# Token-minor instead of token-major scratch for the expert weights in PSUM

## The chip, the cores and the metric

The kernel runs on one core of a Trainium2 chip. The metric is device time in microseconds. The kernel before took 2352.15 us (median of three runs, 2347.31 to 2354.18); the profiled execution is one of the three.

## The reference

Two layers of a decoder trunk over 256 tokens of width 1024. Each layer has a mixing block, a cross-attention into a memory, and an expert layer. Only the last is touched here:

```python
def step(ht):                       # peer_ffn, 8 heads, top 16 of 128 x 128 experts
    ...
    e = a * PEER_KEYS + b           # the expert's number from two indices a and b below 128
    g = jax.nn.softmax(cv, axis=-1)
    act = jax.nn.gelu(jnp.einsum('thkd,td->thk', u_tab[e], ht))
    return jnp.einsum('thk,thkd->td', (g * act).astype(ht.dtype), v_tab[e])
```

Each token picks 128 experts (8 heads by 16) out of 16384, each with an index pair (a, b) and a weight g.

## The kernel before, in words

The kernel does not gather experts. It streams both expert tables through the core and computes all 16384 activations for all tokens, then multiplies them by a dense weight that is zero for every expert that a token did not pick. The activations lie in the tile `big` (under the name `experts`): partition b, then 128 rows of a, then 256 tokens.

**The two streams.** A layer first takes 168 pieces of projection weights, then 256 pieces of the table u (the U stream), then 256 pieces of the table v (the V stream). SyncE loads two pieces at a time into `raw` (line 428); ScalarE rounds each to its high part `w_hi` (line 500); GpSimd subtracts to get the low part `w_lo` (line 454; VectorE does one in eight in the second half of the V stream, line 1685). TensorE makes three products of each: lines 1066 to 1068 in the U stream (four groups of three with 256 columns per piece), 1095 to 1097 in the V stream (two groups of three with 512 columns). In the V stream VectorE also computes the low part of each activation row (line 1623), after ScalarE's high part (line 684).

**The dense weights.** They are made on the side in steps of 8 tokens and 64 values of a. There are 32 steps in the second half of the U stream (a from 0 to 63) and 32 in the first half of the V stream (a from 64 to 127), so 128 in the two layers. For one step:

- VectorE, `hot_rows` (line 1593): one-hot rows over b for 8 tokens, `hot_b`.
- VectorE, `hot_weights` (lines 1601 and 1607): one-hot rows over a, times the weight split into three bf16 parts, `hot_w`.
- TensorE, `weights_step` (line 1034): for each of the 8 tokens three matmuls (`PARTS`), with `hot_b` of the token as the loaded operand and 64 columns of `hot_w` moving. They add up in one bank of the PSUM tile `aux`, 128 partitions by 512 float32 values. The last matmul raises `g_full`.
- VectorE, `weigh` (line 1615): multiplies the bank into the activations, in place, and raises `g_out`.

Two banks of `aux` are used in turn (`s`). In program order the 24 matmuls of a step stand in TensorE's queue between two keys of the stream: one step before every second key (the inner loop has 8 pieces, 4 keys and 2 steps). TensorE waits for `g_out`, `hot_b_made` and `hot_w_made` before it; VectorE's `hot_rows` of the next step waits for `g_full`, as `hot_b` is a single buffer.

**The layout.** Before, the 512 values of the bank are ordered token first: token t and value a lie at t*64 + a. So the matmuls of a token write 64 neighbouring values, and `weigh`, which runs over a and then over the 8 tokens, as `experts` is laid out, reads with a step of 64 values.

Of the kernel before, what the change touches and what calls it, by code (L numbers as in the profile page):

```python
# [110 lines left out]
G_TOK = 8  # L111
# [50 lines left out]
def trunk(nc, x, mem, stream, cols, parb, parr, lnrow, zgw, consts, pm, tril, out):  # L162
    ctx = ExitStack()
    with ctx:
# [130 lines left out]
        aux = ctx.enter_context(nc.psum_tensor("aux", [P, 4, COL], F32))  # L295
# [48 lines left out]
        def bank(name):  # L344
            return aux[:, turn[name][0], :]
# [384 lines left out]
        def _(pe_):  # L730
# [19 lines left out]
            with pe_.Fori(0, DEPTH) as layer:  # L750
# [272 lines left out]
                def weights_step(i, s, half):  # L1023


                    pe_.wait_ge(sig["g_out"].sem, layer * (2 * G_STEPS) + i * 2 + (half * G_STEPS + s + 1))

                    pe_.wait_ge(sig["hot_b_made"].sem, layer * (2 * G_STEPS) + i * 2 + (half * G_STEPS + s + 1))

                    pe_.wait_ge(sig["hot_w_made"].sem, layer * (2 * G_STEPS) + i * 2 + (half * G_STEPS + s + 1))  # L1030
                    into = aux[:, s, :].rearrange("p (t a) -> p t a", t=G_TOK)
                    for r in range(G_TOK):
                        for c in range(PARTS):
                            ins = pe_.matmul(into[:, r, :], hot_b[:, r, :], hot_w[s][:, r, c, :],  # L1034
                                             start=(r == 0 and c == 0), stop=(c == PARTS - 1), skip_group_check=True)
                    ins.then_inc(sig["g_full"].sem, 1)
# [6 lines left out]
                for k0, k1 in ((0, SLOTS_AT), (SLOTS_AT, HALF), (HALF, KEYS)):  # L1043
                    if k0 == SLOTS_AT:

                        e.wait("w_ready")
                        transposes("slot_T0", [ab[:, w, t, :, :] for w in range(2) for t in range(T)])
                        transposes("slot_T1", [cv[:, t, :, :] for t in range(T)])
                        e.settle()
                    if k0 == HALF:  # L1050
                        for b in range(4):
                            pe_.wait_ge(drained[b].sem, drained[b].value(layer, drained[b].per))
                        e.settle()
                    with pe_.Fori(0, (k1 - k0) // 4) as i:
                        for r in range(8):
                            q, kh = r // 2, r % 2
                            if kh == 0:
                                if k0 == HALF and q % 2 == 0:
                                    weights_step(i, q // 2, 0)

                                pe_.wait_ge(sig["u_out"].sem, layer * KEYS + i * 4 + (k0 + q + 1))
                            pe_.wait_ge(lo_ready, layer * PIECES + i * 8 + (HELD + PROJ + 2 * k0 + r + 1))
                            for k in range(4):
                                kt = kh * 4 + k
                                wh = w_hi[:, r % SLOTS, k * P:(k + 1) * P]
                                pe_.matmul(acc[:, q, 0:S], wh, h_hi[:, kt, :], start=(kt == 0), stop=False)  # L1066
                                pe_.matmul(acc[:, q, 0:S], wh, h_lo[:, kt, :], start=False, stop=False)  # L1067
                                ins = pe_.matmul(acc[:, q, 0:S], w_lo[:, r % SLOTS, k * P:(k + 1) * P], h_hi[:, kt, :],  # L1068
                                                 start=False, stop=(kt == KD - 1))
                            ins.then_inc(used, 1)  # L1070
# [6 lines left out]
                for k0, k1 in zip((0, HALF) + MEM_AT, (HALF,) + MEM_AT + (KEYS,)):  # L1077
                    if k0 in MEM_AT:
                        e.ahead = 1
                        memory_T(e, MEM_AT.index(k0))  # L1080
                        e.ahead = 0
                    with pe_.Fori(0, (k1 - k0) // 4) as i:
                        for r in range(8):
                            q, dh = r // 2, r % 2
                            if dh == 0:
                                if k0 == 0 and q % 2 == 0:
                                    weights_step(i, q // 2, 1)

                                pe_.wait_ge(sig["eg_ready"].sem, layer * KEYS + i * 4 + (k0 + q + 1))
                            pe_.wait_ge(lo_ready, layer * PIECES + i * 8 + (HELD + PROJ + U_PIECES + 2 * k0 + r + 1))  # L1090
                            slot = r % SLOTS
                            for t in range(T):
                                ts = slice(t * P, (t + 1) * P)
                                dst = acc[:, 2 * t + dh, :]
                                pe_.matmul(dst, eg[:, q % 2, 0, ts], w_hi[:, slot, :], start=False, stop=False)  # L1095
                                pe_.matmul(dst, eg[:, q % 2, 0, ts], w_lo[:, slot, :], start=False, stop=False)  # L1096
                                ins = pe_.matmul(dst, eg[:, q % 2, 1, ts], w_hi[:, slot, :], start=False, stop=False)  # L1097
                            ins.then_inc(used, 1)
# [6 lines left out]
        def _(dve):  # L1105
            V = nc.vector
# [45 lines left out]
            with dve.Fori(0, DEPTH) as layer:  # L1152
# [115 lines left out]
                for i in range(2):  # L1268
                    use = f"raw_T{i}"
                    d.wait_filled(use)  # L1270
                    v = bank(use).rearrange("p (c s) -> p c s", c=2)
# [11 lines left out]
                for br in range(2):  # L1283
                    use = f"kn_T{br}"
                    d.wait_filled(use)
                    v = bank(use).rearrange("p (g s) -> p g s", g=2)
# [238 lines left out]
                for t in range(T):  # L1525
# [6 lines left out]
                    for h in range(PH):  # L1532
                        for f in range(2):
                            v = rs[:, h, f, :]
# [11 lines left out]
                    for h in range(PH):  # L1546
                        v = cand[:, h].rearrange("p i j -> p (i j)")
# [64 lines left out]
                def weigh(i, s, half):  # L1612

                    v = experts[:, half * HALF:(half + 1) * HALF, bass.ds(i * (2 * G_TOK) + s * G_TOK, G_TOK)]
                    V.tensor_tensor(v, v, aux[:, s % 2, :].rearrange("p (t a) -> p a t", t=G_TOK),
                                    ALU.mult).then_inc(sig["g_out"].sem, 1)

                def weighted(i, q):
# [13 lines left out]
                with dve.Fori(0, G_STEPS // 2 - 1) as i:  # L1632
                    for q in range(2):
                        hot_rows(i, q + 1, 0)
                        weigh(i, q, 0)
                        hot_weights(i, q + 2, 0)
                last = G_STEPS // 2 - 1
                hot_rows(last, 1, 0)
                weigh(last, 0, 0)
                hot_weights(0, 0, 1)  # L1640
                hot_rows(0, 0, 1)
                weigh(last, 1, 0)
                hot_weights(0, 1, 1)

# [150 lines left out]
```

## Time and profile before

| | |
|---|---|
| median of 3 runs | 2352.15 us |
| profiled execution | 2352.15 us, span 2350.3 us |
| mean granted TensorE clock | 0.976 |
| TensorE busy | 2214.8 us (94%) |
| GpSimd busy | 1749.7 us (74%) |
| VectorE busy | 1421.2 us (60%) |
| ScalarE busy | 1167.3 us (50%) |
| DMA | 367.12 MB, mean 156 GB/s |

The span is the time from the first to the last instruction of the profiled execution. PE is TensorE's matmuls, PEld its loads of the stationary operand, which overlap them; DVE is VectorE, ACT ScalarE, POOL GpSimd. Matmuls are pipelined, so the duration of one is longer than the time until the next can start: what a matmul costs in a row of many is read from the start times of its neighbours.

### The profile page before, as it was taken

Reading aid. Unit: us, or ns where it says so; the run is one execution under the profiler, and the core shown is the slowest. Engines: PE = TensorE matmul, PEld = TensorE weight load, DVE = VectorE, ACT = ScalarE, POOL = GpSimd, SP = SyncE. Lnnn points to the kernel's source line nnn. Section 1 sums busy time; section 2 is a strip of 40 time slices with the busy share of each in tenths; the row PEclk is TensorE's granted clock in tenths of the full one; section 3 lists DMA queues with packets and bytes.
Section 4 is the critical chain, followed back from the end, with each engine's and each line's share of the span. In section 5 each row is a group of like instructions: output and inputs, shape, how many; then the busy total and the mean of one; then the engine's idle time right before and its main releaser. Section 6 shows DMA issues by size and latency. Waiting matters only on the chain.

```text
span 2350.3 us, 51315 instructions
## 1 busy us (share of the span) xinstructions
PE 2214.8 (94%) x15526; PEld 1951.9 (83%) x15530; DVE 1421.2 (60%) x2318; ACT 1167.3 (50%) x2273; POOL 1749.7 (74%) x1316
## 2 busy tenths in 40 slices
PE   6999979998999999999989998799989999999998
PEld 5887758997999988888868777689979998888887
DVE  4544445997566788733346453479966667886333
ACT  5445554454444445556544455444544444555564
POOL 4745736997877788888867557469977777888886
PEclk9999999999999999999999999999999999999999
DMA  6423423454444455455554234244544444455654
GB/s 236 146 96 109 144 80 126 161 188 137 165 159 159 157 167 166 168 206 188 189 205 151 94 113 143 83 142 167 181 135 161 161 161 157 166 168 173 202 188 151
DMA packets 100517, 367.12 MB, mean 156 GB/s; under 512 B 11472, under 2 KB 11984, under 8 KB 100176
## 3 DMA queue, kind: packets, MB, share of 16 engines
q1 hardware_dynamic: 97040, 353.41, 45.0%
q10 hardware_dynamic: 3392, 12.66, 1.4%
q8 instruction: 42, 0.69, 0.1%
q14 instruction: 43, 0.35, 0.0%
HBM read 364.98 MB, written 1.05 MB: 156 GB/s over the span
## 4 chain that ended last, share of the span: by engine, by line
PE 44%; issue 2%; DVE 2%; POOL 1%; ACT 1%; POOLq 0%; DVEq 0%; ACTq 0%
PE acc L1066 5%; PE acc L1067 5%; PE acc L1068 5%; PE acc L1095 5%; PE acc L1097 5%; PE acc L1096 5%; PE acc L805 3%; PE acc L807 3%; PE acc L806 3%; PE aux L1034 2%; PE aux L767 1%; POOL w_lo L454 1%; PE aux L917 0%; DVE h_lo L1157 0%; PE aux L852 0%
## 5 line engine op out<-in xcount | busy, mean ns | idle before, releaser
L454 POOL TENSOR_TENSOR w_lo<-raw,w_hi 128x512 fp32r<-128x512 f32 x1312 | 1749.5, 1344 | 588.4 <-ACT w_hi L500 483.6
L500 ACT ACTIVATE w_hi<-raw 128x512 fp32r<-128x512 f32 x1344 | 840.9, 628 | 836.2 <-PE acc L1068 430.4
L1066 PE MATMUL acc<-h_hi,w_hi 128*128 128x256 f32 x2048 | 588.8, 287 | 30.8 <-POOL w_lo L454 30.8
L1067 PE MATMUL acc<-h_lo,w_hi 128*128 128x256 f32 x2048 | 581.0, 284 | 0.0
L1068 PE MATMUL acc<-h_hi,w_lo 128*128 128x256 f32 x2048 | 580.6, 284 | 0.0
L1066 PEld LDWEIGHTS acc<-h_hi,w_hi 128*128 128x128 f32 x2048 | 394.5, 193 | 33.7 <-POOL w_lo L454 33.2
L1095 PE MATMUL acc<-w_hi,eg 128*128 128x512 f32 x1024 | 406.2, 397 | 1.2 <-DVE eg L1623 1.2
L1097 PE MATMUL acc<-w_hi,eg 128*128 128x512 f32 x1024 | 399.6, 390 | 0.0
L1096 PE MATMUL acc<-w_lo,eg 128*128 128x512 f32 x1024 | 398.7, 389 | 0.0
L1067 PEld LDWEIGHTS acc<-h_lo,w_hi 128*128 128x128 f32 x2048 | 394.9, 193 | 0.1
L1068 PEld LDWEIGHTS acc<-h_hi,w_lo 128*128 128x128 f32 x2048 | 394.5, 193 | 0.0
L1623 DVE TENSOR_TENSOR eg<-big,eg 128x256 fp32r<-128x256 f32 x256 | 180.5, 705 | 233.8 <-ACT eg L684 232.8
L1593 DVE TENSOR_TENSOR hot_b<-aux,sel 128x1024 bf16<-128x1024 f32 x128 | 156.8, 1225 | 212.9 <-PE aux L1034 188.9
L805 PE MATMUL acc<-w_hi,h_hi 128*128 128x512 f32 x576 | 247.2, 429 | 33.6 <-POOL w_lo L454 25.0
L807 PE MATMUL acc<-w_hi,h_lo 128*128 128x512 f32 x640 | 256.1, 400 | 0.0
L806 PE MATMUL acc<-w_lo,h_hi 128*128 128x512 f32 x576 | 229.7, 399 | 0.0
L1097 PEld LDWEIGHTS acc<-w_hi,eg 128*128 128x128 f32 x1024 | 192.2, 188 | 41.5
L1095 PEld LDWEIGHTS acc<-w_hi,eg 128*128 128x128 f32 x1024 | 192.4, 188 | 39.6 <-POOL w_lo L454 2.0
L1096 PEld LDWEIGHTS acc<-w_lo,eg 128*128 128x128 f32 x1024 | 192.6, 188 | 38.3
L684 ACT ACTIVATE eg<-big 128x256 fp32r (+1 forms) x256 | 106.7, 418 | 207.3 <-PE acc L1097 207.3
L805 PEld LDWEIGHTS acc<-w_hi,h_hi 128*128 128x128 f32 x576 | 111.5, 194 | 65.7 <-issue 31.8
L807 PEld LDWEIGHTS acc<-w_hi,h_lo 128*128 128x128 f32 x640 | 123.9, 194 | 27.8
(229 smaller groups left out, 2247.7 us busy)
## 6 DMA issues: line engine op xcount, KB each, us to landing
raw<-stream_dram SPq DMA_DIRECT2D x672, 512.0 KB, 3.3
big<-parb_dram ACTq DMA_DIRECT2D x2, 2128.0 KB, 9.4
big<-mem_dram ACTq DMA_DIRECT2D x3, 1024.0 KB, 5.3
big<-pm_dram ACTq DMA_DIRECT2D x2, 768.0 KB, 13.1
big<-parr_dram ACTq DMA_DIRECT2D x2, 640.0 KB, 10.7
X<-x_dram ACTq DMA_DIRECT2D x1, 1024.0 KB, 11.9
out_dram<-X SPq DMA_DIRECT2D x1, 1024.0 KB, 4.0
big<-lnrow_dram ACTq DMA_DIRECT2D x2, 256.0 KB, 11.2
```

Of the source, the lines that this page charges most:

```text
L454: nc.gpsimd.tensor_tensor(w_lo[:, k % SLOTS, :], raw[:, k // PER_CHUNK, k % PER_CHUNK, :], w_hi[:, k % SLOTS, :].bitcast(F32), ALU.subtrac ...
L500: nc.scalar.activation(w_hi[:, k % SLOTS, :], raw[:, (k // PER_CHUNK) % RAW, k % PER_CHUNK, :], ACT.Copy).then_inc(hi_ready, 1)
L805: pe_.matmul(dst, r_hi[:, kt, ts], w_hi[:, slot, :], start=(k == 0), stop=False)
L806: pe_.matmul(dst, r_hi[:, kt, ts], w_lo[:, slot, :], start=False, stop=False)
L807: ins = pe_.matmul(dst, r_lo[:, kt, ts], w_hi[:, slot, :], start=False, stop=(k == depth - 1))
L1066: pe_.matmul(acc[:, q, 0:S], wh, h_hi[:, kt, :], start=(kt == 0), stop=False)
L1067: pe_.matmul(acc[:, q, 0:S], wh, h_lo[:, kt, :], start=False, stop=False)
L1068: ins = pe_.matmul(acc[:, q, 0:S], w_lo[:, r % SLOTS, k * P:(k + 1) * P], h_hi[:, kt, :], start=False, stop=(kt == KD - 1))
L1095: pe_.matmul(dst, eg[:, q % 2, 0, ts], w_hi[:, slot, :], start=False, stop=False)
L1096: pe_.matmul(dst, eg[:, q % 2, 0, ts], w_lo[:, slot, :], start=False, stop=False)
L1097: ins = pe_.matmul(dst, eg[:, q % 2, 1, ts], w_hi[:, slot, :], start=False, stop=False)
L1623: V.tensor_tensor(eg[:, q % 2, 1, :], src, eg[:, q % 2, 0, :].bitcast(F32), ALU.subtract).then_inc(sig["eg_ready"].sem, 1)
```

## The change

The bank's order is swapped: token t and value a now lie at a*8 + t. The matmuls of a token write 64 values with a step of 8 (32 bytes), and `weigh` reads the whole bank as 512 neighbouring values, in the order in which it lies. Instructions, their order on each engine, waits and sizes are the same in both kernels; the two access patterns alone differ.

```diff
@@ weights_step (TensorE)
-                    into = aux[:, s, :].rearrange("p (t a) -> p t a", t=G_TOK)
+                    into = aux[:, s, :].rearrange("p (a t) -> p t a", t=G_TOK)
                     for r in range(G_TOK):
                         for c in range(PARTS):
                             ins = pe_.matmul(into[:, r, :], hot_b[:, r, :], hot_w[s][:, r, c, :],
...
@@ weigh (VectorE)
-                    V.tensor_tensor(v, v, aux[:, s % 2, :].rearrange("p (t a) -> p a t", t=G_TOK),
+                    V.tensor_tensor(v, v, aux[:, s % 2, :].rearrange("p (a t) -> p a t", t=G_TOK),
                                     ALU.mult).then_inc(sig["g_out"].sem, 1)
```

## Rows read from the trace of the kernel before

**Rows 1.** Busy time by engine in the stretches with steps, and after.

```profile
core 0: us, PE busy (x) PEld busy (x) DVE busy (x) ACT busy (x) POOL busy (x), PEclk, DMA share, GB/s
592.00:803.00 211.00, 209.85 (x2308) 208.38 (x2308) 133.59 (x128) 99.34 (x196) 166.98 (x130) 1.00 0.48 160
803.00:1000.00 197.00, 196.93 (x1518) 160.27 (x1518) 162.83 (x186) 97.88 (x188) 163.84 (x125) 1.00 0.49 164
1742.00:1958.00 216.00, 216.00 (x2361) 214.62 (x2360) 131.23 (x127) 101.58 (x200) 172.10 (x133) 1.00 0.49 163
1958.00:2160.00 202.00, 200.78 (x1553) 164.12 (x1553) 165.06 (x189) 100.96 (x194) 167.91 (x127) 1.00 0.49 164
```

**Rows 2.** All waits of TensorE's matmuls, then of its loads, 592 to 1000.

```profile
PE acc L1076 <- ACT big L655: 1.2, 1, 1.2
...
PEld aux L1034 <- issue: 8.1, 31, 0.3
```

**Rows 3.** The chain that ended last, second layer, 1742 to 1958.

```profile
by line: PE acc L1066 30.6%; PE acc L1067 29.4%; PE acc L1068 29.4%; PE aux L1034 10.6%
```

**Rows 4.** Line 1034: instructions, duration ns min/median/max, first and last start.

```profile
L1034 PE MATMUL aux<-hot_w,hot_b x1536: 190/193/203, 592.2 to 2153.5; 128*128 128x64 bf16 x192
L1034 PE MATMUL aux<-sel,hot_b x1536: 193/193/203, 598.7 to 2159.8; 128*128 128x64 bf16 x192
```

**Rows 5.** Timeline of TensorE in the U stream: start, us, instruction.

```profile
696.82 0.28 PE L1068 MATMUL acc<-h_hi,w_lo 128*128 128x256 f32 x1
696.95 0.87 PE L1034 MATMUL aux<-hot_w,hot_b 128*128 128x64 bf16 x24
697.65 0.36 PE L1066 MATMUL acc<-h_hi,w_hi 128*128 128x256 f32 x1
697.86 0.28 PE L1067 MATMUL acc<-h_lo,w_hi 128*128 128x256 f32 x1
697.97 0.28 PE L1068 MATMUL acc<-h_hi,w_lo 128*128 128x256 f32 x1
...
703.49 0.87 PE L1034 MATMUL aux<-sel,hot_b 128*128 128x64 bf16 x24
```

**Rows 6.** Timeline of TensorE in the mixing block, eight transposes of float32.

```profile
1280.86 1.03 PE L767 MATMUL aux<-cst,big 128*128 128x128 f32 x8
1281.65 0.48 PE L805 MATMUL acc<-w_hi,h_hi 128*128 128x512 f32 x1
1281.96 0.39 PE L806 MATMUL acc<-w_lo,h_hi 128*128 128x512 f32 x1
1282.19 0.39 PE L807 MATMUL acc<-w_hi,h_lo 128*128 128x512 f32 x1
```

**Rows 7.** Timeline of VectorE, one step of the U stream, then one of the V stream.

```profile
704.51 1.23 DVE L1593 TENSOR_TENSOR hot_b<-aux,sel 128x1024 bf16<-128x1024 f32 x1 [2.21 <-PE aux L1034]
...
886.43 1.23 DVE L1593 TENSOR_TENSOR hot_b<-aux,sel 128x1024 bf16<-128x1024 f32 x1 [0.83 <-PE aux L1034]
```

**Rows 8.** Lines 1615, 1685 and 1601 on VectorE: duration ns min/median/max.

```profile
L1615 DVE TENSOR_TENSOR big<-big,aux x128: 675/677/689, 595.0 to 2160.0; 128x512 f32 x120, 128x512 f32<-128x512 f32 x8
...
L1685 DVE TENSOR_TENSOR w_lo<-raw,w_hi x32: 676/679/681, 1011.5 to 2338.5; 128x512 fp32r<-128x512 f32 x32
...
L1601 DVE TENSOR_TENSOR sel<-aux,sel x128: 679/684/691, 576.9 to 2149.6; 128x512 bf16<-128x512 f32 x128
```

**Rows 9.** Who waited for line 1034 (us, times).

```profile
  DVE hot_b L1593: 188.9, 124
  DVE big L1615: 5.1, 2
```

## The prediction

> **What bounds the kernel now.** I read the busy time by stretches first, since the changed lines run only in four stretches of the span: the second half of the U stream and the first half of the V stream, in each of two layers. There TensorE is busy 209.85 of 211, 196.93 of 197, 216.00 of 216 and 200.78 of 202 us, at a granted clock of 1.00, which is the upper level of 2.4 GHz; VectorE is busy 61 to 83% and GpSimd 79 to 83% [rows 1]. A busy TensorE is not proof, as its matmuls' ends are modelled, so the waits come second: in the 408 us from 592 to 1000 its matmuls waited 1.2 us for another engine, once, at the change from one stream to the other, and the loads of line 1034 waited 8.1 us for nothing that the trace shows, in 31 places [rows 2]. Third, the chain of the second layer's U stretch holds TensorE's four lines and nothing else, 10.6% of it line 1034 [rows 3]. So here the end is set by TensorE's own queue, and whatever lengthens or shortens one of its instructions goes one to one into the time. VectorE is the one that waits: 188.9 us in 124 places for line 1034 [rows 9].
>
> **The size of the block that is changed.** There are 2 x 1536 = 3072 matmuls of 64 columns on line 1034 [rows 4], 24 in each of 128 steps. Their duration of 193 ns is latency, not cost. The cost comes from start times: a step begins at 696.95, the second matmul behind it starts at 697.86, and these large matmuls follow each other at 0.12 us (697.86 to 697.97, 0.12 on average over the stream), so the block costs 697.86 - 696.95 - 0.12 = 0.79 us, 33 ns per matmul [rows 5]. A check by the period: from 696.95 to 703.49 are 6.54 us, less 48 matmuls of 0.12 us, which is 5.76, leaves 0.78. At 2.4 GHz one column per cycle takes 64 / 2.4 = 26.7 ns, 0.64 us per step, so four fifths of the block is columns, and the rest fixed. All steps together are 128 x 0.79 = 101 us, 4.3% of the span. That is the whole sum on which the TensorE part of the change can act.
>
> **VectorE's part: the read of the bank becomes contiguous.** Now it is read with a step of 64 values, 512 values in 677 ns (median of 128). The same operation with the same number of values, both inputs contiguous, takes 679 ns (line 1685), and line 1601, of the same length, 684 ns [rows 8]. So the step costs nothing today, and removing it gives nothing: 0 ns x 128. If it gave something all the same, the price is bounded: VectorE sits idle for 2.21 us in each step of the U stream and 0.83 us in each of the V stream, waiting for line 1034 itself [rows 7], so a shorter `weigh` only lengthens that wait. At the end of a half nothing overlaps it, which is at most 2 x 2 instructions; even a saving of a fifth of 677 ns there is 0.5 us. I take 0.
>
> **TensorE's part: the write of 64 values now steps by 8 values (32 bytes).** No matmul of this kernel writes PSUM with a step, so no row prices it, and I bound it. From below: if the bank takes a stepped value as fast as a neighbouring one, nothing changes; the only reason for a gain would be the fixed part of the block, and no row links that to the output's order. At the very least the columns stay: 0.79 - 0.64 = 0.15 us per step could go, 19 us in all, which I hold for a bound and no more. From above: the slowest stepped access to this very bank that the trace shows is `weigh`'s own read, 677 ns for 512 values, 1.32 ns per value [rows 8]. At that pace a matmul takes 84.6 ns, 57.9 more than 26.7, and 3072 of them 178 us more. The nearest row between them is of TensorE itself: eight transposes of float32 write 128 columns each, from 1280.86 to the second matmul behind them at 1281.96, less 0.23, which leaves 0.87 us, or 0.85 ns per column, two cycles [rows 6]. It shows a write at half the pace of lines 1034 and 1066, though there it is the operand's type that sets it. I take two cycles per value for the stepped write: adding into a bank is a read and a write of each place, at 2.4 GHz this is by far the fastest access in the trace, every stepped access that I can see is three times slower (1.32 against 0.42 ns per value), and nothing in the rows vouches that a stepped one keeps up. So 26.7 ns more per matmul, 24 x 26.7 = 0.64 us per step, 128 x 0.64 = 82 us.
>
> The Trainium skill ("PSUM — Partial Sum Buffer", Specifications) says that PSUM is fetched in lines of 8 bytes and that any non-contiguous pattern slows matmuls significantly; "Advanced Engine Details and Errata", PSUM Cachelines, adds that every two consecutive elements should be contiguous for best throughput. By that rule two float32 values share a line now and none do after the change, which is twice the accesses, the same 82 us; no run here shows it yet, and VectorE's stepped read at 677 against 679 ns shows that the rule, if it holds, does not reach VectorE.
>
> **Does anything hide the 82 us?** No engine but TensorE is late in these stretches. If a block lasts 1.43 instead of 0.79 us, ScalarE, GpSimd and the loads get 0.64 us to run ahead, but they are already ahead: TensorE waits for none of them there [rows 2], and their buffers hold four pieces, so nothing gained is carried further. VectorE's cycle shifts with `g_full` by the same 0.64 us and the next step comes 0.64 us later, so its 0.83 us of slack in the V stream stays [rows 7]. The 8.1 us per layer ahead of the loads may stay or change by a few us; I count none.
>
> **The sum.** Profiled execution 2352.15 us (2350.3 of span and 1.85 around it), which is also the median: 2352.15 + 82 + 0 = 2434 us.
>
> **The rivals.**
>
> The write keeps up (the other side). If TensorE's output port writes any address per cycle, the block stays at 0.79 us and the kernel at 2352 us; not slower. For it: VectorE's stepped read costs nothing [rows 8], and a bank addressed value by value need not know of neighbours. Against it: VectorE goes at 1.32 ns per value and TensorE at 0.42, so the first says little about the second. The point from which it decides: any stepped write under 0.5 ns per value hides in the fixed part, about 33 ns per matmul.
>
> The write is slower than two cycles. If all stepped values fall where a third or fourth cycle is needed (step 32 bytes is 8 values, so every write of a matmul hits the same place in a wider row), the price goes to 1.32 ns per value: 2352 + 178 = 2530 us. For it: nothing but the bound. Against it: the transposes' two cycles are the slowest pace by TensorE's own hand at which 128 columns go out.
>
> VectorE gains and it counts. `weigh` gets shorter and TensorE's steps start earlier. It needs a step that waits for VectorE, and the matmuls have no such wait [rows 2]; only the 8.1 us of unexplained wait before the loads, 16.2 in both layers, could be a semaphore of VectorE that arrives late. If all of it went: 2336 us. The `weigh` whose `g_out` a step waits for ended long before, so I hold it for unlikely.
>
> **How the numbers follow.** Two cycles per value, 2434 us (own range 2400 to 2445): 0.50. Slower than that, 2445 to 2530: 0.10. A small cost, 2360 to 2400: 0.04. Write keeps up, 2352: 0.32. A gain: 0.04. A measurement of this kernel can tell about 0.3%, 7 us, from no change. So slower 0.64, same 0.32, faster 0.04. The range from 2346 to 2445 leaves out the slowest case and most of the gain, together about 0.13.
>
> **What the profile after would show.** In the U stream the start of a step to the second matmul behind it: 0.91 us now; 1.55 by the forecast, 0.91 if the write keeps up, about 2.3 by the slowest. The period between steps: 6.54 now, 7.18 by the forecast. The duration of line 1034 may stay or grow. `weigh` should read 677 to 684 ns, and VectorE's idle time before line 1593 should stay about 2.2 us or grow in the U stream. The lines 1066 to 1068 and 1095 to 1097 keep their pace outside the steps. The prediction is wrong if the period stays at 6.54, if the granted clock leaves 1.00 in the four stretches, or if TensorE begins to wait for VectorE.

## The result and the profile after

The changed kernel takes 2434.18 us (median of four runs, 2433.69 to 2434.85), the kernel before 2351.24 us in its four. The ratio is 1.0354 with a 95% interval of 1.0336 to 1.0372: 83 us slower, where 82 were forecast.

First the head of the changed kernel's page, then its matmuls of line 1034 and VectorE's read on line 1615 (number, duration in ns min/median/max, first and last start):

```profile
span 2430.8 us, 51319 instructions
PE 2295.4 (94%) x15530; PEld 2032.3 (84%) x15530; DVE 1419.0 (58%) x2318; ACT 1167.6 (48%) x2273; POOL 1747.7 (72%) x1316
...
L1034 PE MATMUL aux<-hot_w,hot_b x1536: 217/247/247, 591.8 to 2233.2; 128*128 128x64 bf16 x192
L1034 PE MATMUL aux<-sel,hot_b x1536: 229/247/247, 598.9 to 2240.1; 128*128 128x64 bf16 x192
...
L1615 DVE TENSOR_TENSOR big<-big,aux x128: 677/678/687, 594.6 to 2240.4; 128x512 f32 x120, 128x512 f32<-128x512 f32 x8
```

TensorE is busy for 80.6 us more, and the span is 80.5 us longer; no other engine's busy time moves by more than 2.2 us. The same 3072 matmuls last 247 ns instead of 193 [rows 4]. VectorE's read takes 678 ns instead of 677 [rows 8].

Second, what a matmul costs, again read from starts. The timeline of TensorE in the U stream of the changed kernel (start, us, instruction):

```profile
692.02 1.51 PE L1034 MATMUL aux<-hot_w,hot_b 128*128 128x64 bf16 x24
693.35 0.36 PE L1066 MATMUL acc<-h_hi,w_hi 128*128 128x256 f32 x1
693.55 0.28 PE L1067 MATMUL acc<-h_lo,w_hi 128*128 128x256 f32 x1
...
699.18 1.51 PE L1034 MATMUL aux<-sel,hot_b 128*128 128x64 bf16 x24
```

From 692.02 to 693.55, less 0.12, the block costs 1.41 us, against 0.79 [rows 5]: 26 ns more for each of 24 matmuls. The period is 7.16 us against 6.54, so the 0.62 us of a block appear whole in the period. Over the 128 steps that is 128 x 0.62 = 79 us of the 80.5 by which the spans differ.

Third, whether anything hid or added to it. Busy time by stretches in the changed kernel (the stretches with steps are longer), then all waits of its matmuls and loads from 592 to 1040, then the chain of the second layer's U stretch:

```profile
592.00:826.00 234.00, 233.01 (x2340) 230.68 (x2338) 135.99 (x131) 99.81 (x197) 166.46 (x130) 1.00 0.45 148
826.00:1024.00 198.00, 198.00 (x1380) 164.41 (x1379) 151.23 (x173) 90.71 (x174) 151.79 (x115) 1.00 0.45 148
...
PE acc L1076 <- ACT big L655: 1.0, 1, 1.0
...
PEld aux L1034 <- issue: 8.1, 31, 0.3
...
by line: PE acc L1066 27.8%; PE acc L1068 27.0%; PE acc L1067 27.0%; PE aux L1034 18.2%
```

TensorE is busy through the stretches at a granted clock of 1.00, waits for as little as before [rows 1, 2], and line 1034 holds 18.2% of the chain instead of 10.6% [rows 3]. VectorE only waits longer (line 1593's idle time in the brackets; then its groups of 128, with busy time, mean ns and idle time, before and after):

```profile
693.70 1.23 DVE L1593 TENSOR_TENSOR hot_b<-aux,sel 128x1024 bf16<-128x1024 f32 x1 [2.86 <-PE aux L1034]
...
886.69 1.23 DVE L1593 TENSOR_TENSOR hot_b<-aux,sel 128x1024 bf16<-128x1024 f32 x1 [1.47 <-PE aux L1034]
...
L1593 DVE TENSOR_TENSOR hot_b<-aux,sel 128x1024 bf16<-128x1024 f32 x128 | 156.8, 1225 | 212.9 <-PE aux L1034 188.9 <-ACT big L655 23.9
...
L1593 DVE TENSOR_TENSOR hot_b<-aux,sel 128x1024 bf16<-128x1024 f32 x128 | 156.8, 1225 | 292.0 <-PE aux L1034 291.9
```

That is 2.86 us in the U stream and 1.47 in the V stream, against 2.21 and 0.83 [rows 7]: 0.65 and 0.64 us more. Over all 128 steps the idle time before line 1593 goes from 212.9 to 292.0 us, 0.62 us more per step, which is what the block grew by.

### The profile page after: what moved, and what is told of

The parts are those of the page before. It is cut to its first block, busy times and chain, and to the rows that moved or that the text cites. A ratio compares the mean times of both kernels' runs of the same rounds, so it can differ in the third digit from the quotient of the medians.

```text
span 2430.8 us, 51319 instructions
## 1 busy us (share of the span) xinstructions
PE 2295.4 (94%) x15530; PEld 2032.3 (84%) x15530; DVE 1419.0 (58%) x2318; ACT 1167.6 (48%) x2273; POOL 1747.7 (72%) x1316
## 4 chain that ended last, share of the span: by engine, by line
PE 44%; issue 2%; DVE 2%; POOL 1%; ACT 1%; POOLq 0%; DVEq 0%; ACTq 0%
PE acc L1066 5%; PE acc L1068 5%; PE acc L1067 5%; PE acc L1095 5%; PE acc L1097 5%; PE acc L1096 5%; PE aux L1034 4%; PE acc L805 3%; PE acc L807 3%; PE acc L806 3%; PE aux L767 1%; POOL w_lo L454 1%; PE aux L917 0%; PE aux L852 0%; DVE h_lo L1157 0%
## 5 line engine op out<-in xcount | busy, mean ns | idle before, releaser
L1593 DVE TENSOR_TENSOR hot_b<-aux,sel 128x1024 bf16<-128x1024 f32 x128 | 156.8, 1225 | 292.0 <-PE aux L1034 291.9
```

## The experiments

The time matched, but a match does not show the reasons: that the write alone pays, that it is two cycles per value, what makes it two, and that nothing is hidden. Nine kernels test these one by one. The edits are against the kernel before, except where it is said. They ran beside it on the same chips, where it had medians of 2353.37, 2353.93 and 2354.18 us in the three groups of runs; a ratio is to the one of its own group.

**Half of the change: the read alone.**

```diff
-                    V.tensor_tensor(v, v, aux[:, s % 2, :].rearrange("p (t a) -> p a t", t=G_TOK),
+                    V.tensor_tensor(v, v, aux[:, s % 2, :].rearrange("p (a t) -> p a t", t=G_TOK),
```

> The kernel before with VectorE's half of the change alone: weigh reads the bank as 512 neighbouring values, TensorE still writes token first (so the weights reach the wrong activations; the time is what is read). Theory (the cost is TensorE's write alone): 2352 us within 5, line 1615 at 677 ns, line 1034 at 193 ns. Rival (the contiguous read gives something back, or costs by itself): off 2352 by 8 us or more either way, and line 1615 off 677 ns.

Measured: 2353.52 us, ratio 1.0005 (0.9993 to 1.0017). VectorE's line 1615 and TensorE's line 1034 by their groups, with the read alone:

```profile
L1615 DVE TENSOR_TENSOR big<-big,aux 128x512 f32 x120 | 81.2, 677 | 0.0
...
L1034 PE MATMUL aux<-hot_w,hot_b x1536: 190/193/203, 588.2 to 2149.5; 128*128 128x64 bf16 x192
```

The contiguous read gives VectorE not one nanosecond: a median of 677 before [rows 8], a mean of 677 here.

**The other half: the write alone.**

```diff
-                    into = aux[:, s, :].rearrange("p (t a) -> p t a", t=G_TOK)
+                    into = aux[:, s, :].rearrange("p (a t) -> p t a", t=G_TOK)
```

> The kernel before with TensorE's half alone: the matmuls write with a step of 8 values, weigh still reads with a step of 64 (weights land in the wrong places). Theory: 2434 us within 5, block of 24 matmuls 0.63 us longer. Rival (write and read together make the cost): clearly under 2430 us.

Measured: 2432.53 us, ratio 1.0340 (1.0317 to 1.0363). TensorE with the write alone:

```profile
642.59 1.51 PE L1034 MATMUL aux<-sel,hot_b 128*128 128x64 bf16 x24
643.91 0.36 PE L1066 MATMUL acc<-h_hi,w_hi 128*128 128x256 f32 x1
644.12 0.28 PE L1067 MATMUL acc<-h_lo,w_hi 128*128 128x256 f32 x1
```

From 642.59 to 644.12, less 0.12, is 1.41 us, as in the changed kernel. The whole cost is in this line.

**A step of 2 values instead of 8.** Line 1615 reads the bank in the new order too (not shown), with one more dimension.

```diff
-                    into = aux[:, s, :].rearrange("p (t a) -> p t a", t=G_TOK)
+                    into = aux[:, s, :].rearrange("p (q a t) -> p q t a", q=G_TOK // 2, t=2)
...
-                            ins = pe_.matmul(into[:, r, :], hot_b[:, r, :], hot_w[s][:, r, c, :],
+                            ins = pe_.matmul(into[:, r // 2, r % 2, :], hot_b[:, r, :], hot_w[s][:, r, c, :],
```

> The bank holds four groups of 128 values, in each a lies at a*2 + t for two tokens: the matmuls write with a step of 2 values (8 bytes) instead of 8, and weigh reads accordingly; the result is whole. Theory (two neighbouring values share an access, and any step breaks that): the same 2434 us as with a step of 8. Rival (the cost grows with the step, or comes from step 8 hitting one place of a wider row): between 2352 and 2415 us.

Measured: 2433.06 us, ratio 1.0344 (1.0319 to 1.0369); the step of 8 had 1.0354. TensorE's block with a step of 2 costs 1.40 us, the changed kernel's to 0.01 us:

```profile
641.62 1.51 PE L1034 MATMUL aux<-hot_w,hot_b 128*128 128x64 bf16 x24
642.94 0.36 PE L1066 MATMUL acc<-h_hi,w_hi 128*128 128x256 f32 x1
643.14 0.28 PE L1067 MATMUL acc<-h_lo,w_hi 128*128 128x256 f32 x1
```

Steps of 8 and of 32 bytes cost the same. So the rival in which a step of 32 bytes hits one place of a wider row has nothing to stand on.

**Runs of two neighbouring values.** The matmul writes two values of a, skips 14, writes two. Line 1615 reads in the same order (not shown), with one more dimension.

```diff
-                    into = aux[:, s, :].rearrange("p (t a) -> p t a", t=G_TOK)
+                    into = aux[:, s, :].rearrange("p (h t k) -> p t h k", t=G_TOK, k=2)
...
-                            ins = pe_.matmul(into[:, r, :], hot_b[:, r, :], hot_w[s][:, r, c, :],
+                            ins = pe_.matmul(into[:, r, :, :], hot_b[:, r, :], hot_w[s][:, r, c, :].rearrange("p (h k) -> p h k", k=2),
```

> The matmuls write in runs of two neighbouring values, the next run 16 values on (a pair of a's, then the tokens, then the pairs); the result is whole. Theory (an access takes an aligned pair of values): no cost, 2352 us within 5, line 1034 at 193 ns. Rival (any non-contiguous pattern is slow): 2434 us.

Measured: 2355.28 us, ratio 1.0004 (0.9993 to 1.0016). TensorE with runs of two:

```profile
L1034 PE MATMUL aux<-sel,hot_b x1536: 193/193/203, 596.0 to 2163.9; 128*128 128x64 bf16 x192
...
641.85 0.87 PE L1034 MATMUL aux<-hot_w,hot_b 128*128 128x64 bf16 x24
642.56 0.36 PE L1066 MATMUL acc<-h_hi,w_hi 128*128 128x256 f32 x1
642.76 0.28 PE L1067 MATMUL acc<-h_lo,w_hi 128*128 128x256 f32 x1
```

This pattern is far from contiguous and costs nothing: its values come in neighbouring twos. The Trainium skill says of PSUM both that any non-contiguous pattern slows matmuls significantly ("PSUM — Partial Sum Buffer", Specifications) and that every two consecutive elements should be contiguous for best throughput ("Advanced Engine Details and Errata", PSUM Cachelines). This run bears out the second and contradicts the first: 193 ns and 2355 us.

**The same runs, on and off the 8-byte boundary.** The two kernels differ in one value of offset: the line with a minus is that of the even starts, the line with a plus that of the odd ones. Both leave the last two values of a out of each matmul, so that the shifted one fits the bank; otherwise both are the kernel with runs of two.

```diff
-                    into = aux[:, s, 0:496].rearrange("p (h t k) -> p t h k", t=G_TOK, k=2)
+                    into = aux[:, s, 1:497].rearrange("p (h t k) -> p t h k", t=G_TOK, k=2)
```

> As the runs of two, but only 62 of the 64 columns of each matmul (31 runs; the last two values of a are left out, so the bank keeps old values there): the twin of the next run. Theory: 2346 to 2352 us, since 62 columns at 2.4 GHz are 0.8 ns shorter each, at most 2.6 us over 3072.

> The same 31 runs of two values, but every run begins one value later, so that no run lies in an aligned pair of 8 bytes (62 of 64 columns; the rest of the bank keeps old values). Theory of aligned pairs: each value needs an access of its own again, about 26 ns more per matmul, 2425 to 2434 us. Rival (it is enough that two values written one after the other are neighbours): the same as with even starts, about 2350 us.

Measured: 2350.24 us with even starts (ratio 0.9985, 0.9972 to 0.9999) and 2429.20 us with odd starts (1.0319, 1.0284 to 1.0354). TensorE with even starts, then with odd starts:

```profile
641.73 0.85 PE L1034 MATMUL aux<-hot_w,hot_b 128*128 128x62 bf16 x24
642.42 0.36 PE L1066 MATMUL acc<-h_hi,w_hi 128*128 128x256 f32 x1
642.62 0.28 PE L1067 MATMUL acc<-h_lo,w_hi 128*128 128x256 f32 x1
```

```profile
642.41 1.47 PE L1034 MATMUL aux<-sel,hot_b 128*128 128x62 bf16 x24
643.69 0.36 PE L1066 MATMUL acc<-h_hi,w_hi 128*128 128x256 f32 x1
643.89 0.28 PE L1067 MATMUL acc<-h_lo,w_hi 128*128 128x256 f32 x1
```

The blocks cost 0.77 and 1.36 us. Neighbouring values that lie in two different pairs of 8 bytes cost as much as values far apart: 79 us in all, and 62 columns by one more cycle are 3072 x 62 / 2.4 = 79 us. So two values go in one cycle each only where they fill an aligned pair of 8 bytes. That the bank takes such a pair in one access, and any other value in an access of its own, is the picture that fits this; the runs show the times and not the accesses.

**Overwriting instead of adding.** Against the changed kernel:

```diff
-                                             start=(r == 0 and c == 0), stop=(c == PARTS - 1), skip_group_check=True)
+                                             start=True, stop=True, skip_group_check=True)
```

> The changed kernel (step of 8) with every matmul of line 1034 marked as first of its group, so that it overwrites and adds to nothing (the sum over parts and, where groups share a bank, older values are lost from the result). Theory of read and write (the second cycle is the read that adding needs): the cost falls away, near 2352 us. Rival (each access takes its cycle whether it adds or not): 2434 us.

Measured: 2431.95 us, ratio 1.0336 (1.0304 to 1.0368), with line 1034 at 247 ns and a block of 1.41 us (645.60 to 647.13, less 0.12):

```profile
645.60 1.51 PE L1034 MATMUL aux<-hot_w,hot_b 128*128 128x64 bf16 x24
646.92 0.36 PE L1066 MATMUL acc<-h_hi,w_hi 128*128 128x256 f32 x1
647.13 0.28 PE L1067 MATMUL acc<-h_lo,w_hi 128*128 128x256 f32 x1
```

Marking each matmul as one that overwrites changes nothing in the time. This speaks against the picture in which the read that adding needs is the second cycle; whether the bank reads in any case, these runs can't tell.

**Transposes with a step.** The float32 transposes that fill a bank in fours (about nine in ten of the 458 recorded on line 767) write with a step of 4 values:

```diff
-                        ins = pe_.transpose(bank(use)[:, at:at + rows], src, ident[0:rows, 0:rows])
+                        to = bank(use)[:, at:at + rows] if len(sources) < 4 or rows < P else bank(use).rearrange("p (c b) -> p b c", b=4)[:, at // P, :]
+                        ins = pe_.transpose(to, src, ident[0:rows, 0:rows])
```

> The kernel before, but the float32 transposes of line 767 that fill a bank in fours write their 128 columns with a step of 4 values (the readers are unchanged, so rows reach the wrong places). They go at two cycles per column already. Theory (the step limits a bank to one value in two cycles): no cost, 2352 us within 7, eight of them still 0.87 us. Rival (the step doubles whatever the matmul takes): about 0.85 us more per eight, roughly 350 transposes, 35 to 40 us more where TensorE is on the path, 2380 to 2392 us.

Measured: 2353.09 us, ratio 1.0006 (0.9992 to 1.0019). TensorE with stepped transposes (the kernel has a line more, so 767 is 768 and 807 is 808):

```profile
1275.91 1.03 PE L768 MATMUL aux<-cst,big 128*128 128x128 f32 x8
1276.70 0.48 PE L806 MATMUL acc<-w_hi,h_hi 128*128 128x512 f32 x1
1277.02 0.39 PE L807 MATMUL acc<-w_lo,h_hi 128*128 128x512 f32 x1
1277.25 0.40 PE L808 MATMUL acc<-w_hi,h_lo 128*128 128x512 f32 x1
```

1277.02 - 1275.91 - 0.23 is 0.88 us for eight, against 0.87 [rows 6]. A step of 4 values lies between the 2 and the 8 that cost a bf16 matmul a second cycle per column, and it is free on a transpose that takes two cycles per column already. So the step does not add a cycle to whatever the instruction takes; it sets a pace of two cycles per value, and hurts what would be faster.

**The step in one of the two banks.**

```diff
-                    into = aux[:, s, :].rearrange("p (t a) -> p t a", t=G_TOK)
+                    into = aux[:, s, :].rearrange("p (a t) -> p t a" if s else "p (t a) -> p t a", t=G_TOK)
...
-                    V.tensor_tensor(v, v, aux[:, s % 2, :].rearrange("p (t a) -> p a t", t=G_TOK),
+                    V.tensor_tensor(v, v, aux[:, s % 2, :].rearrange("p (a t) -> p a t" if s % 2 else "p (t a) -> p a t", t=G_TOK),
```

> The step of 8 in one of the two banks alone, so in every second of the 128 steps; the result is whole. Theory (each longer block goes one to one into the time, as nothing of it is hidden): half of the difference, 2352 + 41 = 2393 us within 6, with periods in the U stream of 6.54 and 7.17 us in turn from one block's end to the next's. Rival (what runs ahead in a long block is given back in the next short one): clearly under 2385 us.

Measured: 2392.00 us, ratio 1.0158 (1.0141 to 1.0174), 38 us over the kernel before, where 41 were expected with a tolerance of 6 (half of the whole change's 80.5 us of span is 40). TensorE's blocks in turn:

```profile
644.49 0.87 PE L1034 MATMUL aux<-hot_w,hot_b 128*128 128x64 bf16 x24
...
651.04 1.51 PE L1034 MATMUL aux<-sel,hot_b 128*128 128x64 bf16 x24
...
658.20 0.87 PE L1034 MATMUL aux<-hot_w,hot_b 128*128 128x64 bf16 x24
...
664.75 1.51 PE L1034 MATMUL aux<-sel,hot_b 128*128 128x64 bf16 x24
```

The periods are 6.55 after a short block, 7.16 after a long one, and 6.55 again after the next short one. What ScalarE and GpSimd gain during a long block is not paid back in the next period.

No kernel here beats the one before. The one with runs of two and the one before cannot be told apart (1.0004, 0.9993 to 1.0016), and the even starts are 0.15% faster (3.7 us) with columns left out: 2.6 us by the count of the columns.

## Why the prediction was right, and where it was not

- **What bounds.** TensorE's own queue: held. Its waits are those of before, and the period grew by what the block grew by. The half dose, 38 us, agrees with one to one.
- **The size of the block.** 0.79 us became 1.41, forecast 1.43; the period 6.54 became 7.16, forecast 7.18.
- **VectorE's read at nothing.** Held, with the read alone at 1.0005 and 677 ns.
- **The write at two cycles per value.** The number held, 26 ns more per matmul measured against 26.7. It was a choice between 0 and 57.9 ns, made by the nearest row, the transposes, whose pace comes from something else; no row of the kernel before could have decided it, and it was given a chance of a half. That the choice came out was luck as far as it rested on the transposes and on the two reasons that follow; the reason that bore it was the one about lines of 8 bytes.
- **The reason given for the two cycles failed in part.** The step of the argument that said "adding into a bank is a read and a write of each place" did not hold up: with every matmul marked to overwrite, the cost is the same 1.41 us per block. What the runs show in its place is a matter of pairs of 8 bytes: aligned pairs at full pace, pairs off the boundary and lone values at half pace.
- **The reason drawn from the slow stepped read of VectorE was no reason.** Every stepped access that the trace shows is slower than TensorE's write, but the contiguous ones on VectorE are just as slow (677 ns for the same line either way), so that comparison told nothing of steps.
- **VectorE's idle time.** The text on the slack said that the 0.83 us of the V stream would stay. It grew to 1.47, and that of the U stream from 2.21 to 2.86. VectorE's work did not grow with the period, so what the block grew by is added to its wait, 0.62 us per step. The slip touched no term of the sum.
- **The point from which the first rival decides.** The prediction let any stepped write under 0.5 ns per value hide in "the fixed part, about 33 ns per matmul". But 33 ns is the whole cost of a matmul; by its own sum the fixed part is (0.79 - 0.64) / 24, 6 ns, and it hid nothing: the block grew by 26 ns per matmul, almost the whole second cycle of 64 columns. The slip touched no term of the sum either.
- **The rivals.** The write that keeps up fell with the result; the slower one fell with it too (1.41 us per block, where it needs about 2.2), and its reason with the step of 2, which costs what the step of 8 costs; the gain through VectorE fell with the read alone, and the 8.1 us ahead of the loads stayed 8.1.

## What to carry to other kernels

Let a matmul that goes at one cycle per column write PSUM in aligned pairs of float32 values, and let the reader take the step: VectorE's multiply of 512 float32 values took 677 ns with a step of 64 and without. The output need not be contiguous, pairs are enough; this was shown for bf16 matmuls of 64 and 62 columns. A float32 transpose, which takes two cycles per column anyway, wrote with a step of 4 at no cost; other matmuls of that pace, and larger ones at full pace, were not tried. Before an access pattern is tidied up for one engine, look which engine is the bound and which side of the exchange it is on.

## What the runs showed of the hardware that was not expected

- The pace of a bf16 matmul's write depended on whether values come in aligned pairs of 8 bytes, and on nothing else that was tried: steps of 2 and of 8 values cost 1.40 and 1.41 us per block, pairs 16 values apart nothing, and the same pairs one value later the full price (0.77 against 1.36 us).
- Adding and overwriting cost the same with a step of 8 (2434 and 2432 us).
- The second cycle is a pace and not an extra: eight float32 transposes took 0.88 us with a step of 4 values and 0.87 without.
- A stepped write shows in the recorded duration of a matmul (247 against 193 ns), though that duration is not what the matmul costs.
